# Reordered weight splits, a held PSUM bank and two split gate blocks in an eight-core encoder step

### Which function is being tuned?

```python
# mLSTM layer: D_MODEL 1024, 8 heads
proj = rmsnorm(x, g_norm) @ w_in
o = proj[..., s3:s4]                       # output gate, 1024 columns
c, n, h = mlstm_scan(q, k, v, li, lf, ...) # states and hidden rows
h = h * rsqrt(mean(h * h) + eps) * g_out * sigmoid(o)
x = x + h @ w_out
# after the mLSTM layer and its FFN
kv = rmsnorm(x, g_kv_norm) @ w_kv
# attention layer
q = (rmsnorm(x, g_mix_norm) @ w_sb_q)
z = einsum(q, k) * scale                   # then log-sigmoid sums, exp, values
x = x + att @ w_sb_o
```

### What was edited?

- The last two blocks of the mLSTM output gate (`wo` 1,2 and 1,3) are split blocks, no longer plain ones.
- The bank that holds the output gate's second half stays held while the four `state` results get their banks; before, it was let go ahead of them.
- For the queries, ScalarE's preparation in the loop stops at the last query block, and one more `prep` follows the copies; VectorE's stops there too, and goes on in stage S between the two groups of masks (`prep(b0 - 2)`).
- In the gate's rows VectorE's `prep(b0 + 4)` stands ahead of the wait for the rows and the scan.

```diff
@@ -122,9 +122,13 @@
 SEAMS = (("out", 0, 0), ("out", 0, 2), ("a", 0, 0), ("a", 0, 2), ("ka", 0, 2), ("ka", 1, 2))
 
 
+
+GATE_ENDS = ((1, 2), (1, 3))
+
+
 def plain(name):
 
-    return name[0] in ("v", "va", "wo") or name in SEAMS
+    return name[0] in ("v", "va") or name[0] == "wo" and name[1:] not in GATE_ENDS or name in SEAMS
 
 
 class Order:
@@ -310,11 +314,12 @@
                 new("num", i)
             goes_on()
             ends("o", 1)
+
             new("hT", 0)
-            held = ()
             if r == 0:
                 for i in range(PAIRS):
                     new("state", i)
+            held = ()
             projection("out", OUT_ORDER, {1: ("hT", 1), 6: ("xT", 0)})
             ffn(lambda: new("xT", 2))
         elif kind == "K":
@@ -949,7 +954,10 @@
                     for at, g in enumerate(gs):
                         if g in ahead:
                             ahead[g]()
-                        plain_block(b + at, 2 * g, out, lambda k: xf[:, k, :])
+                        if b + at in SPLIT:
+                            split_block(b + at, 2 * g, 2, HALF, [(out, *own)])
+                        else:
+                            plain_block(b + at, 2 * g, out, lambda k: xf[:, k, :])
 
                 def keys_turned():
                     copied(pe, USE[r, "kc", w])
@@ -1570,10 +1578,12 @@
                 n = AT["norm", (stage_of(r, "K"), "x")]
                 for c in range(2):
                     for g in range(4):
-                        prep(b0 + 4 * c + g)
+
+                        prep(b0 + 4 * c + g, SPLITS_BEFORE[b0 + 8])
                     u = USE[r, "q", c]
                     full(act, u)
                     freed(a(qtk[:, cut(c)], bank(u), ACT.Copy, scale=nst[:, n, 6:7]), u)
+                prep(b0 + 6)
 
             def values_block(r, c):
                 u = USE[r, "v", c]
@@ -1923,9 +1933,9 @@
                 gate(v.tensor_scalar(gth[0:H, all_], resume[:, all_], -1.0, -NEG_BIG, ALU.add, ALU.mult))
                 prep(b0 + 3)
                 in_u, lf_u = USE[r, "rows", 0], USE[r, "rows", 1]
+                prep(b0 + 4)
                 full(dve, lf_u)
                 gate(v.tensor_tensor_scan(nb[:, all_], resume[:, all_], bank(lf_u)[0:H, all_], 0.0, ALU.mult, ALU.add))
-                prep(b0 + 4)
                 gate(v.scalar_tensor_tensor(out=ga[:, all_], in0=bank(in_u)[0:H, all_], scalar=CAP, in1=nb[:, all_],
                                             op0=ALU.mult, op1=ALU.add))
                 for u in (in_u, lf_u):
@@ -2132,8 +2142,7 @@
                 u = USE[r, "qT", 0]
                 full(dve, u)
                 freed(v.tensor_copy(qT[:, 0:4, :], bank(u).rearrange("p (h t) -> p h t", h=4)), u)
-                for g in range(5, 8):
-                    prep(b0 + g)
+                prep(b0 + 5, SPLITS_BEFORE[b0 + 8])
 
             def queries_turned(r):
                 u = USE[r, "qT", 1]
@@ -2178,6 +2187,7 @@
                 dve.wait_ge(masks_loaded, 2 * 16)
                 masked(r, 0, FGH, tiles[0], bmask)
                 queries_turned(r)
+                prep(b0 - 2)
                 masked(r, 1, FGH, tiles[1], bmask)
                 for g in range(2):
                     softplus(tiles[g], FTILES * g)
```

### What does the profiler show before the change?

How to read it: one execution, slowest core, us unless ns; L and a number is a source line. 1 busy time by engine, 2 the same in 40 slices (tenths; PEclk the granted TensorE clock), 3 DMA queues, 4 the chain that set the end, 5 groups by cost and what they waited for, 6 DMA issues and landing times.

```text
span 411.1 us, 5944 instructions; the slowest of 8 cores (407.9 to 411.1 us)
## 1 busy us (share of the span) xinstructions
PE 394.6 (96%) x2195; PEld 320.5 (78%) x2195; DVE 269.0 (65%) x411; ACT 254.8 (62%) x394; POOL 43.9 (11%) x70
## 2 busy tenths in 40 slices
PE   7999999999799999999999999989999999999991
PEld 7777478888467889889898766747769989899981
DVE  3737967435458677776565867576787776765473
ACT  4669766324945867666467755485657766655472
POOL 2440050000122011010101000001000110101200
PEclk9999999999999999999999999999999999999996
DMA  7999999900359999999999999999989999999301
GB/s 214 304 328 334 332 316 299 316 23 0 104 144 292 305 346 337 322 315 348 332 327 326 328 337 326 311 332 336 249 307 313 285 309 342 321 338 324 128 8 57
DMA packets 31607, 112.18 MB, mean 273 GB/s; under 512 B 3880, under 2 KB 3912, under 8 KB 31568
## 3 DMA queue, kind: packets, MB, share of 16 engines
q1 hardware_dynamic: 29808, 107.23, 80.5%
q0 software_dynamic: 1472, 4.18, 3.7%
q10 hardware_dynamic: 288, 0.29, 0.2%
HBM read 109.80 MB, written 1.89 MB: 272 GB/s over the span
## 4 chain that ended last, share of the span: by engine, by line
PE 86%; DVE 5%; DMA 4%; ACT 3%; issue 1%; POOL 0%; POOLq 0%; DVEq 0%; ACTq 0%
PE banks L845 19%; PE banks L785 8%; PE banks L772 8%; PE banks L774 8%; PE banks L773 8%; PE banks L880 5%; PE banks L879 5%; PE banks L878 5%; DMA wraw<-in_ob 4%; DVE wlo L638 3%; PE banks L791 3%; PE banks L1259 2%; PE banks L983 2%; PE banks L985 1%; PE banks L984 1%; PE banks L1217 1%
## 5 line engine op out<-in xcount | busy, mean ns | idle before, releaser
L638 DVE TENSOR_TENSOR wlo<-wraw,whi 128x1024 fp32r<-128x1024 f32 x127 | 155.1, 1245 | 68.0 <-ACT whi L1297 66.8
L1297 ACT ACTIVATE whi<-wraw 128x1024 fp32r<-128x1024 f32 x127 | 131.2, 1053 | 41.8 <-PE banks L1050 11.2
L845 PE MATMUL banks<-xf,wraw 128*128 128x128 f32 x704 | 82.2, 275 | 0.0
L845 PEld LDWEIGHTS banks<-xf,wraw 128*128 128x128 f32 x704 | 81.0, 192 | 0.7
L772 PE MATMUL banks<-whi,xh 128*128 128x512 f32 (+1 forms) x160 | 65.2, 407 | 1.2 <-DVE wlo L638 1.1
L774 PE MATMUL banks<-whi,xh 128*128 128x512 f32 (+1 forms) x160 | 61.4, 384 | 0.0
L773 PE MATMUL banks<-wlo,xh 128*128 128x512 f32 (+1 forms) x160 | 61.3, 383 | 0.0
L785 PE MATMUL banks<-wraw,xf 128*128 128x512 f32 x96 | 45.5, 607 | 0.1
L772 PEld LDWEIGHTS banks<-whi,xh 128*128 128x128 f32 x160 | 30.1, 188 | 9.7 <-issue 2.2
L773 PEld LDWEIGHTS banks<-wlo,xh 128*128 128x128 f32 x160 | 30.2, 188 | 7.1 <-issue 1.6
L878 PE MATMUL banks<-whi,hb 128*128 128x512 f32 x88 | 35.4, 403 | 0.0
(11 more groups left out here) (286 smaller groups left out, 513.1 us busy)
## 6 DMA issues: line engine op xcount, KB each, us to landing
wraw<-in_a SPq DMA_DIRECT2D x44, 512.0 KB, 11.5
wraw<-in_v SPq DMA_DIRECT2D x44, 512.0 KB, 11.7
wraw<-in_d SPq DMA_DIRECT2D x32, 512.0 KB, 10.6
wraw<-in_e SPq DMA_DIRECT2D x12, 512.0 KB, 13.0
wraw<-in_wo SPq DMA_DIRECT2D x8, 512.0 KB, 20.1
wraw<-in_wv SPq DMA_DIRECT2D x8, 512.0 KB, 19.4
wraw<-in_out SPq DMA_DIRECT2D x8, 512.0 KB, 15.7
wraw<-in_ka SPq DMA_DIRECT2D x8, 512.0 KB, 14.4
```

The source lines that it names most:

```text
L638: ve.tensor_tensor(wlo[:, s, :], wraw[:, b % NRAW, :], fb(whi[:, s, :]), ALU.subtract).then_inc(w_split, 1)
L845: ins = mm(out["v"][:, cut(i, P)], wraw[:, b % NRAW, cut(k, P)], xf[:, k, :], start=(k == 0), stop=(k == KT - 1))
L1297: a(whi[:, s % NSP, :], wraw[:, c % NRAW, :], ACT.Copy).then_inc(w_high, 1)
```

### What were the times without the change?

| | before |
|---|---|
| time, median of 3 runs | 412.99 us (412.65 to 431.44) |
| the profiled execution's own time | 412.86 us |
| span of its slowest core | 411.1 us |
| spans of the 8 cores | 407.9 to 411.1 us |
| granted TensorE clock, by core | 0.988 to 0.995 |
| TensorE busy | 394.6 us (96%) |
| VectorE busy | 269.0 us (65%) |
| ScalarE busy | 254.8 us (62%) |
| DMA moved | 112.18 MB, mean 273 GB/s |

### What did the forecast say?

TensorE was taken to bound the kernel where the change acts, with few holes; 1.1 (rows) + 1.1 (queries) + 1.2 (bank and split blocks) = 3.4 us, from 413.0 to 409.6 us, range 406.9 to 412.8 us.

### What happened to the run time?

Change in run time: -0.3%.

The changed kernel takes 411.49 us (median of 8 runs, 410.90 to 412.08) against 412.88 us before. The ratio is 0.997 with a 95% interval of 0.9958 to 0.9982: faster by 0.2 to 0.4%, or about 1.2 us, where 0.8% was forecast. The kernel before took 415.70 us there and 412.39 us beside the other four, so experiments are read by ratio.

A forecast was written before the change was run, and what follows sets the result against it.

The forecast's parts named there:

- The step that failed: Output gate: bank held and two blocks split remove 3.1 us; two more low halves on VectorE leave about 1.2 us.
- The bank: State products: holding the output gate's bank removes TensorE's 2.5 us wait for ScalarE's tanh copy.
- The rows: Query projection: a low weight half made ahead of the scan, while VectorE waits, removes about 1.1 us.
- The queries: Last query transposes: ScalarE copies queries first, 1.4 us goes; 0.3 us charged near running sums, about 1.1 us stays.
- The rival: Gate and masks: 2.46 us extra low halves each fall on VectorE's chain, waits return, about 415 us; no separate chance.

The follow-up runs named there:

- the other four: Changed kernel with gate blocks plain (0.9914) or VectorE's order changed (411.52 us); kernel before with only gate blocks split (1.0011) or only the bank held (0.9928).

### Why was the prediction right or wrong?

The forecast was 409.6 us (range 406.9 to 412.8) from 413.0 us, a gain of 3.4 us. Measured were 411.49 us against 412.88 us; the ratio of 0.997 is a gain of 1.2 us. The time lies in the range, but the gain is under half of what was forecast. Where TensorE is said to be ahead or behind below, its instructions in two traces were matched one to one, counted from 41 us on; "six cores" are the six of eight whose clock did not fall in the kernel before.

**The main cause.** The two gate blocks that became split put two more weight conversions on VectorE between the gating of the hidden rows and the addition of the projection to x, which TensorE's next transposes wait for. That stretch takes 9.3 us without them and 11.6 us with them. It took 10.3 us in the kernel before on the six cores, where TensorE was late. The changed kernel with these two blocks plain again took 408.84 us, a ratio of 0.9914 to the kernel before: 0.56 percentage points better than the change as it is, or 2.3 us. So the other three edits together gain about 3.5 us, and the two split blocks take 2.3 us of it back.

**The step that failed.** Holding the bank was to remove TensorE's 2.5 us wait at the state products, and splitting two gate blocks to save it 0.65 us; of these 3.1 us the forecast said "I expect about 1.2 us to be kept". On the six cores none is kept: TensorE is 4.1 us ahead at the state products, 0.9 us of it from the edit to the gate's rows, and 0.16 us behind at the start of the FFN, so bank and split together lose 1.1 us. The mechanism was named rightly (two more low halves, in the places of the four that may be held), but it was priced against two idle stretches of VectorE that could not take it. The one of 1.59 us was a wait for ScalarE ahead of those same low halves, behind a table load, and stays as 1.68 us. The one of 1.86 us was TensorE's lateness on the two cores whose clock had fallen, and is 0.17 us on the other six. Low halves do not fit into a wait for their own input. Putting two of them behind the scaling of h, with nothing else changed, did not help (411.52 us in one run): they still stood ahead of the addition to x. The 0.65 us was too high as well: the two gate blocks took TensorE 3.03 us split and 3.54 us plain, start to start, which saves 0.5 us.

ScalarE's table load (1.28 us at 110.85 us in the changed kernel) sits in that chain. The Trainium skill, "ScalarE: Activation LUTs", section "What ACT_TABLE_LOAD costs", puts the load at about 1283 ns; the trace agrees.

**The bank.** The 2.5 us wait was taken as a full gain for TensorE, given back later in part. With the bank alone changed, 2.7 us at the state products became 1.2 us at the start of the FFN on the six cores, as VectorE and ScalarE's own chain beside it (9.3 us from the gating to the addition) was only 1.0 us shorter than the path through the wait.

**What was not foreseen** is that waits were also followed by a lower clock. Behind the 2.5 us wait, the granted clock fell to 0.50 for some 3 us on 2 of 8 cores, which cost 1.68 us, and the time is that of the slowest core. With the bank alone changed the kernel took 409.69 us (0.9928), a gain of 3.0 us where the six cores show 1.2 us. On the slowest core before, the return of the 1.68 us made a loss of 1.1 us at the gate a gain of 0.7 us. The Trainium skill, "TensorE: Matmul & The Clock Gate", section "The HAM clock gate (the "warmup" mystery)", states that the array has two clocks, 1.2 and 2.4 GHz, and drops to the lower when idle; the 0.50 and 1.00 of the windows agree, though the same 2.5 us without work was followed by the lower clock on only 2 of 8 cores.

**The rows** (one low half made ahead of the scan of the gate's rows) were forecast at 1.1 us. TensorE wins 1.30 us at the query projection and keeps 0.91 us up to the output gate, and with this edit alone the ratio was 0.9969 (0.9942 to 0.9995), a gain of 0.2 to 2.4 us. The term holds nearly in the traces; the time is too noisy to size it.

**The queries** (ScalarE copies them before it converts the next weights) were forecast at 1.4 us less 0.3 us. The 0.3 us is right: all cores lose 0.29 to 0.30 us at the running sums. The 1.4 us was one core's figure: in the execution profiled before, three of eight cores waited at the last query transposes by 0.9, 1.0 and 1.4 us (a fourth by 0.12 us), with ScalarE held up by weights that arrive later on some cores than on others. Core 6, with the most, won 2.05 us by the end of the scores; cores 1, 2 and 7 won nothing and lost the 0.3 us. With this edit alone the ratio was 0.9934 on a chip where the kernel before took 415.70 us and, in the old order, six of eight cores waited.

**Why the total still fell.** On the core that was slowest before (6), the parts sum to 0.91 us (rows), 0.67 us (gate, with the clock), 2.05 us (queries) and -0.30 us (sums): 3.3 us, about the 3.4 us that was forecast from that core's trace. Its whole span fell by 2.0 us only, from 411.1 to 409.1 us: 0.73 us went to a longer start, ahead of 41 us, where cores differ from execution to execution, and 0.6 us behind the last product. And the metric moves to the core that is slowest then. Quiet cores (1, 2, 7) ended 0.45 us behind where they stood, so the slowest span is 409.3 us, on core 3. Over 12 runs before and 8 after, the slowest core gained 1.0 us in the mean, and the mean of all cores 0.4 us.

**The rival** (about 415 us, waits coming back for VectorE's work) had the direction of the loss on quiet cores: the four new waits of TensorE, 3.4 us in all between the state products and the end of the mLSTM output projection, are of this kind. It fails as a total, since the waits at the query projection and at the query transposes did not come back. How much of the gain of single runs is the fall of the clock, and how much the late weights, can't be split exactly: which cores are hit differs from execution to execution.

### What carries over to other kernels?

Before counting idle time as room for added work, see what ended it: a wait for the very input of that work stays as it was, and a wait for an engine that the change makes earlier disappears. When work moves through a ring with few places, follow the next block that the ring displaces, up to the first instruction that the critical engine waits for. On several cores, price each term on the slowest core and on a quiet one; a term that only the slowest has is worth at most its distance to the next.

### What did the runs show of the hardware?

- Behind a TensorE wait of 2.54 to 3.02 us at the state products the granted clock stayed at 1.00 on some cores and was at 0.50 on others of the same execution: 17 of 32 cores in the four profiled executions that had the wait (2, 4, 5 and 6 of 8), none of 32 in the four that had not. The cost was 1.68 us on 14 of the 17, and 1.5, 1.6 and 2.8 us on the others.
- Cores of one execution get the same weights at different times: at the last query transposes TensorE's wait behind them was at most 0.12 us on five cores and 0.88 to 1.44 us on the others, and 0.56 to 2.75 us on six cores of another chip.
- A split block is cheaper for TensorE (the two gate blocks took 3.03 us split, 3.54 us plain), but each costs 1.06 us of ScalarE and 1.23 us of VectorE. Where those two are on the path, as behind the gate here, plain is faster by 2.3 us for two blocks.
